# Modulation weights in buffers of their own, and all eight modulation products ahead of the first projection tile

**Profile.** How to read it: one execution, slowest core, us unless ns; L and a number is a source line. 1 busy time by engine, 2 the same in 40 slices (tenths; PEclk the granted TensorE clock), 3 DMA queues, 4 the chain that set the end, 5 groups by cost and what they waited for, 6 DMA issues and landing times.

```text
span 1129.7 us, 13875 instructions
## 1 busy us (share of the span) xinstructions
PE 1052.7 (93%) x4890; PEld 845.1 (75%) x4890; DVE 910.0 (81%) x877; ACT 640.4 (57%) x582; POOL 252.3 (22%) x212
## 2 busy tenths in 40 slices
PE   4899898798999899989999999999999999999966
PEld 2676676486888788887888888888888888888842
DVE  2474687878979734768999999999999999999937
ACT  5556687661112211245777777677776767777714
POOL 0020142123321100011441323323132232313210
PEclk9599998899999999989999999999999999999989
DMA  9622112122664633269999999999999999999549
GB/s 333 194 54 79 37 38 76 37 75 75 204 206 150 260 113 112 94 210 420 424 401 387 375 380 378 383 381 381 380 380 381 389 382 373 382 394 383 198 166 394
DMA packets 73868, 295.38 MB, mean 261 GB/s; under 512 B 12678, under 2 KB 47590, under 8 KB 61543
## 3 DMA queue, kind: packets, MB, share of 16 engines
q1 hardware_dynamic: 64024, 277.54, 65.0%
q0 software_dynamic: 9504, 16.80, 3.9%
q10 hardware_dynamic: 304, 0.57, 0.1%
HBM read 283.33 MB, written 29.36 MB: 277 GB/s over the span
## 4 chain that ended last, share of the span: by engine, by line
PE 77%; DVE 7%; DMA 7%; ACT 3%; issue 3%; POOL 1%; SPq 1%; POOLq 0%; DVEq 0%; ACTq 0%
PE main L750 11%; PE main L751 11%; PE main L752 11%; PE lat L750 11%; PE lat L752 10%; PE lat L751 10%; PE main L1039 3%; PE lat L877 2%; DMA piece<-in_ada_w 2%; PE b L1069 1%; DMA fin_y<-y_d 1%; DMA piece<-in_w_in 1%; PE b L922 1%; DMA m_d<-m_row 1%; PE b L769 1%
## 5 line engine op out<-in xcount | busy, mean ns | idle before, releaser
L1773 DVE TENSOR_TENSOR w_lo<-raw,w_hi 128x2048 fp32r<-128x2048 f32 x192 | 428.8, 2288 | 20.2 <-ACT w_hi L1337 20.2
L1337 ACT ACTIVATE w_hi<-raw 128x2048 fp32r<-128x2048 f32 x192 | 353.4, 1910 | 4.7 <-PE lat L752 4.5
L750 PE MATMUL lat<-w_hi,xT_hi 128*128 128x512 f32 x512 | 206.6, 404 | 2.6 <-DVE xT_lo L2010 2.6
L752 PE MATMUL lat<-w_hi,xT_lo 128*128 128x512 f32 x512 | 201.0, 393 | 0.0
L751 PE MATMUL lat<-w_lo,xT_hi 128*128 128x512 f32 x512 | 200.0, 391 | 0.0
L683 POOL DMA_INDIRECT y_d<-y_e,id_now x32 | 67.5, 2111 | 351.3 <-DVE y_e L2025 349.6
L750 PE MATMUL main<-h_hi,ws_hi 128*128 128x512 f32 x320 | 129.6, 405 | 5.3 <-POOL ws_lo L626 4.5
L751 PE MATMUL main<-h_lo,ws_hi 128*128 128x512 f32 x320 | 125.9, 393 | 0.0
L752 PE MATMUL main<-h_hi,ws_lo 128*128 128x512 f32 x320 | 125.7, 393 | 0.0
L750 PEld LDWEIGHTS lat<-w_hi,xT_hi 128*128 128x128 f32 x512 | 96.9, 189 | 29.3 <-DVE w_lo L1773 7.7
L752 PEld LDWEIGHTS lat<-w_hi,xT_lo 128*128 128x128 f32 x512 | 96.5, 188 | 21.1
(11 more groups left out here) (309 smaller groups left out, 1644.5 us busy)
## 6 DMA issues: line engine op xcount, KB each, us to landing
raw<-in_exp_w_gate SPq DMA_DIRECT2D x32, 2048.0 KB, 13.3
raw<-in_exp_w_up SPq DMA_DIRECT2D x32, 2048.0 KB, 15.3
raw<-in_exp_w_down SPq DMA_DIRECT2D x32, 2048.0 KB, 14.7
piece<-in_ada_w SPq DMA_DIRECT2D x24, 1024.0 KB, 5.3
piece<-in_w_in SPq DMA_DIRECT2D x10, 1024.0 KB, 6.1
fin_y<-y_d SPq DMA_DIRECT2D x8, 1024.0 KB, 12.2
x_all<-in_x SPq DMA_DIRECT2D x2, 2048.0 KB, 11.1
piece<-in_w_out SPq DMA_DIRECT2D x4, 1024.0 KB, 5.9
```

The lines of the kernel that those rows point to most:

```text
L750: pe.matmul(out_ap, a[0], b[0], start=first, stop=False)
L752: return pe.matmul(out_ap, a[1], b[0], start=False, stop=last)
L1337: act.activation(w_hi[k][:], raw[c.slot][:, UNIT * hf:UNIT * hf + UNIT], ACT.Copy).then_inc(S["hi_done"], 1)
L1773: dve.tensor_tensor(w_lo[k][:], raw[c.slot][:, UNIT * hf:UNIT * hf + UNIT], w_hi[k][:], ALU.subtract)\
```

**Old kernel.**

| | us |
|---|---|
| median of three runs | 1130.35 |
| lowest and highest of them | 1129.57, 1130.44 |
| the profiled execution, time | 1131.48 |
| the profiled execution, span | 1129.7 |
| PE busy in the span | 1052.7 (93%) |
| DVE busy | 910.0 (81%) |
| ACT busy | 640.4 (57%) |

**Computes.**

```python
def rmsnorm(x, g):
    return x * rsqrt(mean(x * x, axis=-1) + NORM_EPS) * g

def block(x, ctx_s, c, c_ctx, ...):
    mod = silu(c) @ ada_w + ada_b                    # 1024 -> 6 x 1024
    sh1, sc1, g1, sh2, sc2, g2 = split(mod, 6)
    mod_c = silu(c_ctx) @ ada_w + ada_b
    csh1, csc1, ... = split(mod_c, 6)
    h_lat = rmsnorm(x, norm1_g) * (1 + sc1) + sh1    # 1024 tokens x 1024
    h_ctx = rmsnorm(ctx_s, norm1_g) * (1 + csc1) + csh1   # 256 tokens x 1024
    xr_l, gr_l, v_l, bgt_l, cgt_l = split(h_lat @ w_in, ...)   # 5 x 512 columns
    xr_c = (h_ctx @ w_in)[..., :512]
    ...
    # RG-LRU recurrence in both directions over xr (latent scans start from the
    # context's end state), gelu(gr) gate, grid short convolution of cgt * v, gate bgt
    x = x + g1 * (concat(y_rnn, y_conv) @ w_out)
    m_l = rmsnorm(x, norm2_g) * (1 + sc2) + sh2
    x = x + g2 * hier_moe(m_l, ...)   # top 1 of 4 groups, top 2 of its 8 experts, SwiGLU 1024-512-1024
    return x

out = rmsnorm(block(...), final_norm_g)   # float32, (1, 1024, 1024)
```

**Change tried.** The modulation pieces get five buffers of their own (three in the part of the x buffer that no token tile uses, two in the place of the context features, which are written later). The ring of three is left to the projection weights and later pieces, so the first three weight pieces are issued during the front; the context rows are loaded behind the modulation pieces. TensorE runs products 6 and 7, `turn_mod(3)` and the turns of the last latent units ahead of projection tile 0. The tile is no longer broken off; the turns of the context units now stand behind its features 3 and 5 (at j == 4 and j == 6). On VectorE the reciprocal for the context rows (`roots(2)`) comes ahead of `mod_cols(3)`, on ScalarE the scaling of the context rows comes ahead of units 12 to 15. Two semaphores are merged into others, with the same order of work. The core of the diff:

```diff
--- before.py
+++ after.py
@@ -199,6 +199,8 @@
         h_tmp = place("h_tmp", [P, 4, 512], F32, aT)
         squared = place("squared", [P, D], F32, aT + 8 * K)
         mod_row = place("mod_row", [P, 2, PIECE], F32, aT + 12 * K)
+        ada1_at = [aY + 40 * K, aY + 48 * K, aY + 56 * K, aH + 64 * K, aH + 72 * K]
+        ada1_buf = [place(f"ada1_buf{i}", [P, KT, PIECE], F32, at) for i, at in enumerate(ada1_at)]
         silu_z = place("silu_z", [P, KT, 32], F32, where["odd_sum"])
         piece = [place(f"piece{i}", [P, KT, PIECE], F32, aWR + 8 * K * i) for i in range(RING)]
         ws_hi = [place(f"ws_hi{i}", [P, KT, P], F32R, aWS + 8 * K * i) for i in range(2)]
...
@@ -333,6 +335,7 @@
             fx0 fx1 frow_in fadd fsum moe_done_v fsq fstd fout out_done moe_done_a moe_done_p""".split()
         S = {n: sem(n) for n in names}
         ring_in = [sem(f"ring_in{i}") for i in range(RING)]
+        ada1_in = [sem(f"ada1_in{i}") for i in range(5)]
         fin_in = [sem(f"fin_in{i}") for i in range(NT)]
         raw_in = [sem(f"raw_in{i}") for i in range(RAW)]
 
@@ -344,11 +347,10 @@
 
 
         ada1 = [("ada1", i + w * N_ADA1 // 2) for i in range(N_ADA1 // 2) for w in range(2)]
-        kinds = ada1[:N_ADA1 - 2] + [("w", 0)] + ada1[N_ADA1 - 2:]
+        kinds = []
         a2 = 0
         for n, n_a in enumerate((0, 0, 1, 1, 1, 2, 2, 3, 4, 2)):
-            if n:
-                kinds.append(("w", n))
+            kinds.append(("w", n))
             kinds += [("ada2", a2 + i) for i in range(n_a)]
             a2 += n_a
         N_ADA2 = a2
@@ -378,8 +380,6 @@
         what_index = {w: n for n, w in enumerate(what)}
 
         def piece_src(kind, i):
-            if kind == "ada1":
-                return ada[:, :, PIECE * i:PIECE * (i + 1)]
             if kind == "ada2":
                 return ada[:, :, 2 * D + PIECE * i:2 * D + PIECE * (i + 1)]
             if kind == "w":
@@ -466,9 +466,7 @@
                 if n >= RING:
 
                     kind, m = kinds[n - RING]
-                    if kind == "ada1":
-                        sp.wait_ge(S["mv_done"], ada1.index(kinds[n - RING]) + 1)
-                    elif kind == "ada2":
+                    if kind == "ada2":
                         sp.wait_ge(S["acc_set"], m + 1)
                     elif kind == "w":
                         sp.wait_ge(S["m_lo"], last_tile[m] + 1)
@@ -477,14 +475,24 @@
                 sp.dma_start(piece_dst(n), piece_src(*kinds[n])).then_inc(ring_in[n % RING], 16)
 
             sp.dma_start(x_all[:, 0:4, :], x_rows[:, 0:4, :]).then_inc(S["x0_in"], 16)
+
+            def load_ada1(q):
+                if q >= 5:
+                    sp.wait_ge(S["mv_done"], q - 4)
+                i = ada1[q][1]
+                sp.dma_start(ada1_buf[q % 5][:], ada[:, :, PIECE * i:PIECE * (i + 1)]).then_inc(ada1_in[q % 5], 16)
+
+            load_ada1(0)
+            load_ada1(1)
+            sp.dma_start(x_all[:, 4:8, :], x_rows[:, 4:8, :]).then_inc(S["x1_in"], 16)
+            for q in range(2, 6):
+                load_ada1(q)
             load_piece(0)
+            load_ada1(6)
+            load_ada1(7)
+            sp.dma_start(x_all[:, 8:10, :], A["ctx"][0].rearrange("(t p) d -> p t d", p=P)).then_inc(S["xc_in"], 16)
             load_piece(1)
-            sp.dma_start(x_all[:, 4:8, :], x_rows[:, 4:8, :]).then_inc(S["x1_in"], 16)
             load_piece(2)
-            load_piece(3)
-            sp.dma_start(x_all[:, 8:10, :], A["ctx"][0].rearrange("(t p) d -> p t d", p=P)).then_inc(S["xc_in"], 16)
-            for n in range(4, N_ADA1 + 2):
-                load_piece(n)
 
             sp.wait_ge(S["gatew_zero"], 1)
             for d in range(2):
@@ -496,7 +504,7 @@
             sp.dma_start(w_route[:, :, 8:NR], A["router_exp_w"][0].rearrange("(j p) n -> p j n", p=P)).then_inc(S["route_in"], 16)
             sp.dma_start(b_route[0:1, 0:NG], A["router_group_b"]).then_inc(S["route_in"], 16)
             sp.dma_start(b_route[0:1, 8:NR], A["router_exp_b"]).then_inc(S["route_in"], 16)
-            for n in range(N_ADA1 + 2, piece_no[("w", 4)]):
+            for n in range(RING, piece_no[("w", 4)]):
                 load_piece(n)
 
             sp.wait_ge(S["rows_zero"], 1)
@@ -757,8 +765,7 @@
 
             def modulation(q):
 
-                pn = piece_no[ada1[q]]
-                piece_wait(pe, pn)
+                pe.wait_ge(ada1_in[q % 5], 16 * (q // 5 + 1))
                 if q >= 2:
                     pe.wait_ge(S["mrow_set"], q)
                 if q >= 3 and q % 2:
@@ -766,7 +773,7 @@
                 for part in range(2):
                     for g in range(4):
                         j = 2 * g + part
-                        mm = pe.matmul(row_bank(q)[32 * g:32 * g + 32, 0:PIECE], silu_z[:, j, :], piece[pn % RING][:, j, :],
+                        mm = pe.matmul(row_bank(q)[32 * g:32 * g + 32, 0:PIECE], silu_z[:, j, :], ada1_buf[q % 5][:, j, :],
                                        start=(part == 0), stop=(part == 1), tile_position=(0, 32 * g))
                 mm.then_inc(S["mv_done"], 1)
 
@@ -796,7 +803,7 @@
 
             pe.wait_ge(S["silu_set"], 2)
             pe.wait_ge(S["params_in"], 8 * 16)
-            pe.transpose(lat[:, 1, 0:NROWS], prm[0:NROWS, :], ident[0:NROWS, 0:NROWS]).then_inc(S["params_turned"], 1)
+            pe.transpose(lat[:, 1, 0:NROWS], prm[0:NROWS, :], ident[0:NROWS, 0:NROWS]).then_inc(S["c_turned"], 1)
             pe.wait_ge(S["params_set"], 1)
             modulation(0)
             modulation(1)
@@ -817,6 +824,12 @@
             turn_mod(2)
             for u in range(9, 12):
                 turn(u)
+            modulation(6)
+            modulation(7)
+            turn(12)
+            turn_mod(3)
+            for u in range(13, N_LAT):
+                turn(u)
 
             def main_tile(n, slot, uses, with_ctx):
 
@@ -829,15 +842,8 @@
                 w = (ws_hi[slot], ws_lo[slot])
                 for j in range(KT):
                     if n == 0:
-                        if j == 4:
-                            modulation(6)
-                            modulation(7)
-                            turn(12)
-                            turn_mod(3)
-                            for u in range(13, N_LAT):
-                                turn(u)
-                        if j == KT - 1:
-                            for u in range(N_LAT, N_LAT + 4):
+                        if j in (4, 6):
+                            for u in range(N_LAT + 2 * j - 8, N_LAT + 2 * j - 4):
                                 turn(u)
                         pe.wait_ge(S["unit_lo"], max(i for i, (g, ju) in enumerate(units) if ju == j and g < 2) + 1)
                     for h in range(2):
@@ -850,9 +856,6 @@
                 if with_ctx is not None:
                     if with_ctx:
                         pe.wait_ge(S["ctx_free"], with_ctx)
-                    if n == 0:
-                        for u in range(N_LAT + 4, len(units)):
-                            turn(u)
                     for j in range(KT):
                         if n == 0:
                             pe.wait_ge(S["unit_lo"], N_LAT + j + 1)
@@ -1210,16 +1213,16 @@
             unit_pair(10)
             split(1)
             squares(2)
+            scale_rows(2, 8)
             unit_pair(12)
             unit_pair(14)
-            scale_rows(2, 8)
             for u in range(N_LAT, len(units), 2):
                 unit_pair(u)
 
             act.wait_ge(S["lam_w"], 1)
             act.activation(spt[:, 1, :], spt[:, 0, :], ACT.Exp, scale=-1.0).then_inc(S["lam_exp"], 1)
             act.wait_ge(S["lam_w"], 2)
-            act.activation(spt[:, 3, :], spt[:, 2, :], ACT.Ln).then_inc(S["lam_ln"], 1)
+            act.activation(spt[:, 3, :], spt[:, 2, :], ACT.Ln).then_inc(S["lam_exp"], 1)
 
             count = {"g": 0}
 
@@ -1518,7 +1521,7 @@
 
             dve.wait_ge(S["consts_set"], 1)
             dve.tensor_reduce(sel[:], ident[:].rearrange("p (g r) -> p r g", g=4)[:, 0:2, :], AX, ALU.add).then_inc(S["sel_set"], 1)
-            dve.wait_ge(S["params_turned"], 1)
+            dve.wait_ge(S["c_turned"], 2)
             dve.tensor_copy(prmT[:], lat[:, 1, 0:NROWS]).then_inc(S["params_set"], 1)
             dve.wait_ge(S["params_set"], 1)
             roots(0)
@@ -1551,6 +1554,7 @@
             unit_h(10)
             unit_l(9)
             unit_l(10)
+            roots(2)
             mod_cols(3)
             unit_h(12)
             unit_l(11)
@@ -1558,7 +1562,6 @@
             unit_h(14)
             unit_l(13)
             unit_l(14)
-            roots(2)
             unit_l(15)
             for u in range(N_LAT, len(units), 2):
                 unit_h(u)
...
```

(6 more changed lines are left out.)

**Predicted.** It took TensorE's work to bound the kernel from tile 0 on: start near 62.5 us, then 12.6, 2.0 and 2.8 us, end near 79.9 against 74.61 before. That +5.3 us gave 1135.7 us, range 1133.0 to 1138.0.

**Effect.** New time over old: 1.0038, so close to no change.

| | us |
|---|---|
| changed kernel, median of 8 runs | 1133.93 (1131.12 to 1135.02) |
| kernel before, median of 8 runs beside them | 1128.73 (1126.21 to 1130.44) |
| ratio, changed to before | 1.0038, 95% interval 1.0026 to 1.0051 |
| span of the profiled execution, before and after | 1129.7 and 1133.2 |

The change makes the kernel slower by 0.38%, which is 4.3 us of 1128.73 (2.9 to 5.8). The two medians lie 5.2 us apart, inside that interval; what follows goes by the ratio.

A forecast was written before the change was run, and what follows sets the result against it.

The forecast's parts named there:

- the copy of row 6 waits for the context sums: Front, VectorE: product 6 can run near 49 us, but its row copy waits behind roots(2) and ends near 55.5 us.
- the last scale columns near 60.8 us, tile 0 near 62.5: End of the front: scale columns set near 60.8 us, as before (60.74); tile 0 starts behind turn(15), near 62.5 us.
- 3.6 us of tile 0 at 1.2 GHz, the tile ends near 79.9 us, tile 1 shifts by 5.3: Tile 0 on TensorE: 48 latent matmuls take 12.6 us, context turns 2.0, context matmuls 2.8; tile 1 began at 74.61 before.
- the context units would be ready in time: Tile 0, context half: the context units are ready in time in the new order, already counted in the +5.3 us.
- the displaced work and the lower clock: Tile 0: all 48 latent matmuls come behind turn(15); a matmul takes 0.43 us at 1.2 GHz at first, later 0.23.
- loads are not the limit: Front of the kernel: loads aren't the limit, so early loads buy nothing and the wait for product 6 is only renamed.
- nothing else was ready: Front, kernel before: TensorE ran features 0 to 3 of tile 0 in time in which nothing else was ready.
- the shift stays to the end, and the early weight piece returns some tenths: Tile 1 to the end: tile 1 and first gates follow TensorE, keeping +5.3 us; the second weight piece may return tenths.
- The forecast's rival, that the context sums don't hold VectorE: Front: product 7 runs at once, tile 0 runs from 57 to 73 us, 1128.7 us; faster 0.07, within 0.2% 0.09.

**Why the prediction was right, and where it was off.**

**The main cause.** In the changed kernel VectorE has to compute the reciprocal for the context rows, which the change moved up in its queue, before it may copy row 6 of the modulation, and so it stands still for 3.32 us until ScalarE has the standard deviation from the context sums (the instruction at 53.58 us). TensorE, which no longer has the first half of projection tile 0 to do in that time, waits 6.38 us between products 6 and 7, and its granted clock falls from 2.4 to 1.2 GHz for the 8 us that follow. With the reciprocal moved one call later, and nothing else changed, the kernel took 0.9985 of the time before (0.9966 to 1.0004) instead of 1.0038 (1.0026 to 1.0051). With TensorE's old order alone put back, which leaves VectorE's wait in place, it took 0.9988 (0.9975 to 1.0001). So neither the held copy nor the run-through tile costs alone; the two together do.

**Forecast: slower by 5.3 us, to 1135.7.** The prediction held: measured 4.3 us by the ratio and 5.2 us by the medians, at 1133.93 us, inside the range of 1133.0 to 1138.0. Of the 1.8 us to the forecast time, 1.6 us are its starting point: it added to 1130.35 us, and beside the changed kernel the kernel before took 1128.73.

**Step: the copy of row 6 waits for the context sums, so the early product is worth nothing.** Right. The copy was forecast to end near 55.5 us and ended at 54.41, right behind the standard deviation and the reciprocal. With the new order of work on all engines and the old buffers and loads, VectorE's idle time is the same 3.32 us.

**Step: the last scale columns near 60.8 us, tile 0 near 62.5.** Off by 1.5 and 1.2 us (59.30 and 61.31). In the profiled execution TensorE was at 2.4 GHz at 46 us, where that of the kernel before had 1.2, so the turns ahead of product 6 were quicker, and ScalarE's standard deviation came at 53.58 instead of 54.52 us. With the order of work alone changed, in an execution at 1.2 GHz there, tile 0 started at 62.61 us.

**Step: 3.6 us of tile 0 at 1.2 GHz, the tile ends near 79.9 us, tile 1 shifts by 5.3.** The mechanism was right, the size off in this trace. Only the first matmuls took 0.43 and 0.32 us, and tile 1 started at 77.41 us, a shift of 2.80. That shift compares two executions whose clocks stood at different levels at 46 us. Between traces at the same level it is 4.7 us (new order of work with the old buffers and loads, 79.35, against before, 74.61; both at 1.2 GHz from 41 to 50 us) and 6.9 us (changed, 77.41, against the changed kernel with TensorE's old order, 70.47; both at 2.4 GHz from 46 to 50 us). By the ratios of the times the first pair is 4.9 us apart (1.0043 to 1), the second 5.6 us (1.0038 to 0.9988), and the changed kernel 4.3 us from the one before.

**What the 6.9 us consist of.** With 20 matmuls, whose result is not used, put into the wait between products 6 and 7, tile 1 started at 73.81 us. To the 77.41 of the changed kernel that is 3.6 us. Of these 0.2 are an earlier copy of row 6 (53.80 us against 53.99), and 3.4 are what the lower clock costs in product 7, the turns and the head of tile 0. To the 70.47 of TensorE's old order it is 3.3 us, which is what is left of the displaced half tile. Its 24 matmuls of 0.23 us are 5.5 us, but in the old order TensorE also waited 0.9 us ahead of feature 6 (61.1 to 62.04 us), and its context half took 3.9 us (66.59 to 70.47) against 2.9 in the changed kernel (74.54 to 77.41). That the context units would be ready in time in the new order was thus right as well. The prediction had the displaced work and the lower clock in its sum, but took the clock as it stood before; that the new wait itself makes it fall it did not say. On this the Trainium skill (TensorE: Matmul & The Clock Gate, "HAM oscillation — how this bites in real kernels") warns of idle gaps between bursts of matmuls, after which the array runs cold again; here the gap of 6.38 us was followed by a granted share of 0.50, as was the gap of 2.29 us in the kernel in which ScalarE forms the context sums earlier, and the gaps of 0.92, 1.03 and 1.62 us by 1.00.

**Step: loads are not the limit.** Right. With the new buffers and loads and the old order of work the kernel took 0.9984 of the time before (0.9967 to 1.0002). With the old ring and loads and the new order, product 6 ran at 49.35 us without a wait. So the prediction's remark that nothing else was ready while the first half of tile 0 ran is wrong for product 6, which was ready there with the loads of before.

**Step: the shift stays to the end, and the early weight piece returns some tenths.** Right as far as the trace goes: 2.8 us at the first gate product, 2.3 at the second group of gates, 3.0 at the output projection, 3.5 at the end. What came back at the second gates was lost again by the output projection.

**The forecast's rival, that the context sums don't hold VectorE, at 1128.7 us (0.15% under before).** It did not happen in the changed kernel, but its price fits: with the reciprocal one call later, product 7 ran at 52.44 us, tile 0 started at 56.29 (forecast 57), and the kernel took 0.9985 of the time before. The interval (0.9966 to 1.0004) holds 1, and the new buffers and loads with the old order of work gave 0.9984, so no gain from running the tile through is shown.

**Left open.** The times of the kernel with 20 matmuls in the wait (1.0020, 1.0004 to 1.0037) lie above what its trace promises, so how much of the 4.3 us is the clock's, as a mean over executions, isn't settled. Each kernel left one trace.

**What to carry to other kernels.**

Before work is taken out of the middle of a tile to let the tile run through, look at what that engine would wait for without it: here half a tile would have covered the wait that the early reciprocal made in VectorE's queue, and run through, nothing covered it. When a call is moved up in an engine's queue, find the time at which its own operand is ready, and put it behind whatever another engine needs sooner; one reciprocal of 0.17 us in the wrong place was worth about 6 us by the ratios of the times (1.0038 and 0.9985). A wait of TensorE is to be priced with the granted clock of the stretch behind it, not by its length alone.

**What the runs showed of the hardware.**

The granted clock at one and the same point of nearly the same work differs from trace to trace. From 46 to 50 us it was 1.2 or 1.3 GHz in five of the eight traces and 2.4 in three, although the work on TensorE up to 46 us is the same but for the order of the loads and what it moves. The levels part earlier: from 30 to 34 us three traces are at 1.2 GHz and five at 2.4, and two of these five are at 1.2 again from 46 to 50 us. Two kernels have the same order on TensorE: the changed one with the order of before on all engines (1.3 GHz from 46 to 50 us) and the one with the order of before on TensorE alone (2.4 GHz). Their product 6 ran at 54.94 and 52.45 us, before the other differences of the two come into play. Each trace is of another kernel, but the mean granted share over the span also differs between executions of one kernel: 0.962 to 0.976 in 35 of the kernel before. The Trainium skill (TensorE: Matmul & The Clock Gate, "What's actually happening") calls the number of slow matmuls at a kernel's start run-variable; in these traces the middle of the kernel varies in that way. Two single traces can thus show another shift than the times: 2.80 us against 4.3 here.
